# Rows paced by the weight units, and half of the second pass's convolution taken off VectorE

### Which function is being tuned?

```python
a = rmsnorm(h, norm_mix_g)
zc, zq, zk, zv, zg = split(a @ w_in)
# branch C: GLU, causal depthwise convolution of 31 taps, LayerNorm, SiLU, pointwise product
u = zc_a * sigmoid(zc_gate)
y_conv = silu(layernorm(depthwise_conv(u, dw_w) + dw_b)) @ w_conv_out
# branch A: banded attention, 16 heads, a sink per head
p = exp(s - m)
p = p / (sum(p) + exp(sink - m))
y_attn = (p @ v) @ w_attn_out
h = h + (sigmoid(g_conv) * y_conv + sigmoid(g_attn) * y_attn) @ w_out
# expert layer: 8 heads, 16 of 16384 experts each, so 128 rows of peer_u and 128 of peer_v per token
q = rmsnorm(h, norm_ffn_g) @ w_q
idx, gates = top 16 by product keys, softmax
hid = einsum("tkd,td->tk", peer_u[idx], xn)
h = h + einsum("tk,tkd->td", gelu(hid) * gates, peer_v[idx])
out = rmsnorm(h, final_norm_g)
```

### Which lines change?

- Rows are rationed: the model clock gives `until` 2.5 rows for each weight unit's time, with at most seven saved up. The model clock itself is longer: `VISIT_US` per visit, and `late` for all that follows.
- In the second pass, channel pairs 1 and 3 (four of eight chunks of 128 channels) are convolved by ScalarE, which makes the products, and GpSimd, which adds them. The additions sit in GpSimd's queue among the row gathers, up to four before a gather. Each mix step of the first branch makes 16 products on ScalarE.
- The softmax numerators are scaled on ScalarE, in four instructions, and `norm` on VectorE comes ahead of `score`.
- Block 1's expert choice no longer waits for block 0's `peer_u` rows: `tops` has two copies, and only block 0's eight heads must have been chosen.

```diff
--- before
+++ after
 VP = 4
 DG = 4
 HG = 4
-HEAD_STEPS = 14
+ROWS_PER_UNIT = 2.5
+POOL_PAIRS = (1, 3)
+TAPS_PER_MIX = 16
+ADDS_PER_ROW = 4
+VISIT_US = 0.6
 SLOPES = [float(np.float32(np.power(np.float32(2.0), np.float32(-8.0 * (h + 1) / NQ)))) for h in range(NQ)]
 
 GROUPS = ((0,), (1, 2, 3))
 ...
         iota16i = sumi[:, :].bitcast(I32)
         g2b = cut(O, 0, D)
         diag = cut(O, D, DG, P)
+        pool_acc, pool_tap = cut(M, 3072, 2, t3), cut(A, 14 * t3, 2, t3)
         gfin, fjunk = cut(A, 0, D), cut(A, D, D)
         g1T, g2T = vecs[:, 0:16], vecs[:, 40:56]
         cbT, lgT, lbT = vecs[:, 16:24], vecs[:, 24:32], vecs[:, 32:40]
 ...
                 g, bi = of_block(m)
                 return g.h[:, bi, :]
 
+            used = 0
+            budget = 0.0
+            upto = 0.0
+
             def u_row(m, n):
+                nonlocal used
+                used += 1
                 s, before = row_slot(m, 0, n)
                 v.wait_ge(gathered[s], 16 * (before + 1))
                 v.scalar_tensor_tensor(out=ring[:, s, :], in0=ring[:, s, :], scalar=1.0, in1=xy, op0=ALU.mult, op1=ALU.mult,
                                        accum_out=hid[:, n:n + 1]).then_inc(slot_used[s], 1)
 
             def v_row(m, n, last):
+                nonlocal used
+                used += 1
                 s, before = row_slot(m, 1, n)
                 v.wait_ge(gathered[s], 16 * (before + 1))
                 if last is None:
 ...
                 for h in range(PH):
                     if m == 0 and h + 1 < PH:
                         choose(0, h + 1)
+                        heads_of_0 = h + 2
                         if h + 1 == PH - 1:
                             gate_shift(0)
                             aside("gexp", 0)
 ...
 
             def until(t):
 
-                nonlocal turns
+                nonlocal turns, budget, upto
+                budget = min(budget, float(RING)) + max(0.0, ROWS_PER_UNIT * (t - upto) / g2.unit_us)
+                upto = max(upto, t)
                 while clock < t:
                     turns += 1
-                    if (turns % 5 and step_taps()) or step_rows() or step_taps():
+                    before = used
+                    if (turns % 5 and step_taps()) or (budget > 0 and step_rows()) or step_taps():
+                        budget -= used - before
                         continue
                     break
 
 ...
                         v.wait_ge(glu_done, CC * g.n + c + 1)
                         v.wait_ge(halo_done, g.n + 1)
                     if n:
-                        v.wait_ge(conv_step, g.n * (2 * TAPS * 4) + it * 2 * TAPS + n - 1)
-                    elif it:
-                        v.wait_ge(conv_step, g.n * (2 * TAPS * 4) + it * 2 * TAPS)
+                        v.wait_ge(conv_step, base + n - 1)
+                    elif base:
+                        v.wait_ge(conv_step, base)
                     if k == 0:
                         v.tensor_scalar(g.acc[:, j, :], src, w, cbT[:, c:c + 1], ALU.mult, ALU.add).then_inc(conv_step, 1)
                     else:
                         v.scalar_tensor_tensor(out=g.uT[:, c, 0:g.t] if k == TAPS - 1 else g.acc[:, j, :], in0=src, scalar=w,
                                                in1=g.acc[:, j, :], op0=ALU.mult, op1=ALU.add).then_inc(conv_step, 1)
-                    yield (g.t + 100) / 960
+                    yield (g.t + 205) / 960
 
             def all_taps(g, done):
                 for it in range(4):
+                    if g.n and it in POOL_PAIRS:
+                        continue
                     while not done[it]:
                         yield BLOCKED
                     yield from conv(g, it)
 ...
                 v.tensor_tensor(s_sub, sinks[:, HG * hg:HG * (hg + 1)], s_max, ALU.subtract).then_inc(negmax_ready, 1)
 
             def norm(g, i):
-                lo, b = P if g.blocks[i // 4] == 0 else 0, i % 2
+                b = i % 2
                 s_sum, s_exp, s_inv = soft[:, b, 2, :], soft[:, b, 4, :], soft[:, b, 5, :]
                 v.wait_ge(exp_done, g.heads0 + i + 1)
                 attn.did(v.tensor_tensor(s_inv, s_sum, s_exp, ALU.add))
                 attn.wait()
-                attn.did(v.reciprocal(s_inv, s_inv))
-                attn.wait()
-                v.tensor_tensor(g.Sc[:, b, :, lo:], g.Sc[:, b, :, lo:],
-                                s_inv.unsqueeze(2).to_broadcast([P, HG, 2 * P - lo]), ALU.mult).then_inc(p_ready, 1)
+                v.reciprocal(s_inv, s_inv).then_inc(inv_ready, 1)
 
             def glu(g, it, b):
                 v.wait_ge(*ready[("a", g.n, it, b)])
 ...
             def layer_norm(g, part):
                 c0 = CC * g.n
                 if part == 0:
-                    v.wait_ge(conv_step, (g.n + 1) * (2 * TAPS * 4))
+                    v.wait_ge(conv_step, 2 * TAPS * (6 if g.n else 4))
+                    if g.n:
+                        v.wait_ge(tap_added, 4 * (TAPS - 1))
                     for c in range(1, CC):
                         if c > 1:
                             sums.wait()
 ...
                         lns.did(v.tensor_tensor(g.uT[:, c, 0:g.t], g.uT[:, c, 0:g.t], g.rstd, ALU.mult))
 
             def products(g, branch, it):
+                if g.n and (branch, it) == (0, 7):
+                    v.wait_ge(tap_added, 4 * (TAPS - 1))
                 for j in range(2):
                     v.wait_ge(free[j], turn[("gate", g.n, branch, it, j)] + 1)
                     v.wait_ge(*ready[("branch", g.n, branch, it, j)])
 ...
                         v.sem_inc(mix_done, 1)
 
             def dense(g):
-                nonlocal here, taps, clock, chosen
+                nonlocal here, taps, clock, chosen, upto
                 here = ("q",)
-                us, fast = g.unit_us, g.t / 960 + 0.16
+                us, fast, late = g.unit_us, g.t / 960 + 0.2, 0.0
                 glu_ok = [False] * 4
                 taps = all_taps(g, glu_ok)
-                clock = 0.0
+                clock = upto = 0.0
                 if g.n == 0:
                     v.memset(g.uT[:, :, 0:PAD], 0.0).then_inc(halo_done, 1)
                 until(U_GLU * us)
-                per = us / g.visits
+                per = us / g.visits + VISIT_US * g.n
                 for w in range(visits_of(g)):
                     here = ("glu", w)
                     t = U_GLU * us + (w + 1) * per
 ...
                         dense_op(t, fast)
                         if b == 1:
                             glu_ok[u // 4] = True
+                            used_at[("glu", u // 4)] = used
+                    if w % PER_V == QK_V and 1 <= w // PER_V <= 4 * g.nb:
+                        until(t)
+                        norm(g, w // PER_V - 1)
+                        dense_op(t, 0.6)
                     said = visit(g, w)
                     if said is not None and said[0] == "qk":
                         until(t)
                         score(g, said[1])
                         dense_op(t, 4.2)
-                    if w % PER_V == QK_V and 1 <= w // PER_V <= 4 * g.nb:
-                        until(t)
-                        norm(g, w // PER_V - 1)
-                        dense_op(t, 1.8)
                 if g.n == 0:
                     v.wait_ge(glu_done, CC)
                     v.tensor_copy(g2.uT[:, :, 0:PAD], g.uT[:, :, g.t:g.t + PAD]).then_inc(halo_done, 1)
+                late = visits_of(g) * per - 16 * us
                 for branch in range(2):
                     u = (U_A, U_B)[branch]
                     if branch:
                         while taps is not None:
                             step_taps()
+                        used_at[("norm",)] = used
                         layer_norm(g, 0)
                         clock += 7 * fast
                     for what, it in MIX_ORDER:
                         here = ("mix", branch, what, it)
                         u += 2 if what == "gate" else 1
                         if branch and (what, it) == ("gate", 0):
-                            until(u * us - 0.6 * us)
+                            until(late + u * us - 0.6 * us)
                             layer_norm(g, 1)
                             dense_op(0, 8 * fast)
                         elif branch and (what, it) == ("gate", 1):
-                            until(u * us - 0.6 * us)
+                            until(late + u * us - 0.6 * us)
                             layer_norm(g, 2)
-                            dense_op(u * us - 0.6 * us, 8 * fast + g.t / 150)
+                            dense_op(late + u * us - 0.6 * us, 8 * fast + g.t / 150)
+                            late += us * 0.6
                         elif what == "branch":
-                            until(u * us)
+                            until(late + u * us)
                             products(g, branch, it)
-                            dense_op(u * us, (4 if branch else 2) * fast)
```

(86 more changed lines are left out.)

### Where does the old version spend its time?

One profiled execution on the slowest core, in us unless ns is written; L12 is line 12 of the kernel. 1 busy time (PEld: TensorE's weight loads), 2 busy tenths in 40 slices (PEclk: granted clock), 3 DMA queues, 4 the chain that ended last, 5 costly groups with the idle time before them and its releaser, 6 DMA issues.

```text
span 3669.9 us, 23325 instructions
## 1 busy us (share of the span) xinstructions
PE 2170.4 (59%) x8363; PEld 1372.9 (37%) x8363; DVE 2809.8 (77%) x3528; ACT 266.3 (7%) x597; POOL 972.2 (26%) x1032
## 2 busy tenths in 40 slices
PE   8989988999999688899000265500026550003565
PEld 8988855655555357765000022200012220001221
DVE  2711394678987858766999988899998889998776
ACT  2120101320020000010000000000000000000000
POOL 0000031011222323200333333333333334333332
PEclk9999999999999898999555577755557775556777
DMA  8887896558889999952799999999999999999998
GB/s 284 270 297 241 277 393 257 173 206 294 301 311 407 417 360 416 398 210 69 323 428 427 427 427 428 427 411 427 427 418 427 427 427 416 427 427 428 427 427 342
DMA packets 371602, 1314.54 MB, mean 358 GB/s; under 512 B 20208, under 2 KB 237600, under 8 KB 238624
## 3 DMA queue, kind: packets, MB, share of 16 engines
q0 software_dynamic: 147456, 1073.81, 70.3%
q1 hardware_dynamic: 224032, 239.25, 19.8%
HBM read 1308.79 MB, written 4.19 MB: 358 GB/s over the span
## 4 chain that ended last, share of the span: by engine, by line
PE 45%; DMA 36%; DVE 14%; issue 2%; POOL 1%; ACT 1%; another core or an unknown queue 1%; DVEq 0%; POOLq 0%; SPq 0%; ACTq 0%
PE PS L326 33%; DMA ring<-in_peer_u,idx 17%; DMA ring<-in_peer_v,idx 14%; DVE ring L690 8%; PE PS L543 6%; PE PS L465 4%; DVE PS L701 3%; DMA raw<-in_w_out 2%; DMA raw<-in_w_in 1%; POOL ring L1281 1%; DMA B<-in_x 1%; PE PS L309 1%; DMA raw<-in_peer_w_q 0%; PE PS L368 0%
## 5 line engine op out<-in xcount | busy, mean ns | idle before, releaser
L543 PE MATMUL PS<-ring,O 128*128 128x512 f32 x768 | 557.7, 893 | 1359.8 <-DMA ring<-in_peer_v,idx 1359.8
L690 DVE SCALAR_TENSOR_TENSOR ring<-ring,PS 128x2048 f32<-128x2048 f32 x512 | 1160.5, 2285 | 52.1 <-DMA ring<-in_peer_u,idx 32.7
L701 DVE SCALAR_TENSOR_TENSOR PS<-ring,hact,PS 128x2048 f32<-128x2048 f32 x412 | 970.2, 2355 | 200.6 <-DMA ring<-in_peer_v,idx 144.0
L1281 POOL DMA_INDIRECT ring<-in_peer_u,idx x512 | 491.8, 960 | 1746.1 <-DVE ring L690 1210.5
L543 PEld LDWEIGHTS PS<-ring,O 128*128 128x128 f32 x768 | 213.5, 292 | 1703.3 <-DMA ring<-in_peer_v,idx 1442.2
L1281 POOL DMA_INDIRECT ring<-in_peer_v,idx x512 | 479.4, 936 | 922.0 <-DVE PS L701 427.2
L326 PE MATMUL PS<-B,raw 128*128 128x384 f32 x1856 | 621.3, 494 | 38.1 <-DMA raw<-in_w_in 37.0
L326 PEld LDWEIGHTS PS<-B,raw 128*128 128x128 f32 x1856 | 353.9, 193 | 287.5 <-DMA raw<-in_w_in 39.7
L326 PE MATMUL PS<-ring,raw 128*128 128x128 f32 x2880 | 335.3, 279 | 11.6 <-DMA raw<-in_peer_w_q 5.2
L326 PEld LDWEIGHTS PS<-ring,raw 128*128 128x128 f32 x2880 | 331.5, 196 | 14.1 <-DMA raw<-in_peer_w_q 5.3
L465 PE MATMUL PS<-raw,A 128*128 128x256 f32 x768 | 179.4, 398 | 31.7 <-DMA raw<-in_w_out 20.1
(11 more groups left out here) (217 smaller groups left out, 1190.3 us busy)
## 6 DMA issues: line engine op xcount, KB each, us to landing
raw<-in_w_in SPq DMA_DIRECT2D x116, 1024.0 KB, 6.3
raw<-in_w_out SPq DMA_DIRECT2D x32, 1024.0 KB, 7.9
raw<-in_peer_w_q SPq DMA_DIRECT2D x32, 1024.0 KB, 5.5
raw<-in_w_attn_out SPq DMA_DIRECT2D x16, 1024.0 KB, 6.3
raw<-in_w_conv_out SPq DMA_DIRECT2D x16, 1024.0 KB, 7.9
ring<-in_peer_u,idx POOLq DMA_INDIRECT x512, 14.5
ring<-in_peer_v,idx POOLq DMA_INDIRECT x512, 12.4
A<-in_x SPq DMA_DIRECT2D x3, 1024.0 KB, 9.7
```

Of the source, the lines that this page charges most:

```text
L543: ins = pe.matmul(PS[:, b, :], diag[:, j % DG, :], ring[:, s, b * 512:(b + 1) * 512], start=j == 0, stop=j == HK // VP - 1)
L690: v.scalar_tensor_tensor(out=ring[:, s, :], in0=ring[:, s, :], scalar=1.0, in1=xy, op0=ALU.mult, op1=ALU.mult, accum_out=hid[:, n:n + 1]). ...
L701: v.scalar_tensor_tensor(out=xy, in0=ring[:, s, :], scalar=hact[:, n:n + 1], in1=xy, op0=ALU.mult, op1=ALU.add).then_inc(slot_used[s], 1)
L1281: pool.indirect_dma_start(ring[:, s, :], None, table[0], bass.IndirectOffsetOnAxis(idx[:, m, n:n + 1], 0)).then_inc(gathered[s], 16)
```

### How long did it take before?

| | |
|---|---|
| time, median of 3 runs | 3669.18 us (3668.69 to 3675.72) |
| profiled execution, its own time | 3671.65 us |
| span of the profile | 3669.9 us |
| TensorE matmul busy | 2170.4 us (59%) |
| VectorE busy | 2809.8 us (77%) |
| ScalarE busy | 266.3 us (7%) |
| GpSimd busy | 972.2 us (26%) |
| moved by DMA | 1314.54 MB, 358 GB/s over the span |
| TensorE granted clock, mean | 0.785 |

### What did the forecast say?

DMA engines were taken to bound blocks 1 to 3, and TensorE the second dense pass, except late, where row gathers crowd out weights. 3669 - 85 (fewer waits) - 44 (earlier rows) + 20 (additions) = 3560 us, range 3480 to 3645 us.

### Did it help?

The edit cost 1.8% of the run time.

The changed kernel took 3738.22 us (median of four runs, 3735.52 to 3739.51) against 3670.98 us for the kernel before in the same comparison: a ratio of 1.018, interval 1.0164 to 1.0196. It is 67 us slower, where 3560 us had been forecast.

The account below looks back on a forecast made before the run.

Parts of the forecast that it names:

- The picture of two stages: Blocks 1 to 3: 768 rows at the DMA engines' pace, 1881 us, untouched; before that, TensorE mostly paces the second dense pass.
- the charge of 20 us for the additions in GpSimd's in-order queue: Second dense pass: gathers behind additions wait for ScalarE's product, and that for a gate of TensorE; 20 us lost.
- A rival of the prediction: Eight mix steps: additions hold gathers, VectorE is late, TensorE waits 160 us in all; ends at 3700 us; chance of slower 0.09.
- 18 rows in the idle end of the dense pass, worth -44 us: End of second dense pass: block 1's choice comes free of block 0, so some 18 rows are used there, 44 us gained.
- The gain of 85 us from fewer gathers against the weights: Out projection: rows rationed at 2.5 per unit compete less with weights; 85 of 111 us of waits go.
- the rival for the 97.5 us: First branch's mix, additions-later run: additions and products cost by their work; time within 20 us of 3738 us; no chance given.
- the taps were mostly off the path: VectorE, second dense pass: 76 us of taps taken off are mostly not on the path, making room for earlier rows.

### Why was the prediction wrong?

The prediction was 3560 us, and the kernel took 3738.22 us. The picture of two stages held: from block 1's input on, 768 rows take the same time in both kernels, 1912.4 us before and 1914.0 us after, at a DMA share of 1.01 over 600 us. What failed is the sum for the stage ahead of it. It had 20 us for the added work, -44 us for earlier rows and -85 us for fewer gathers; measured were +97.5, +44.0 and -85.0 us, and the rest is small.

- **The main cause of the slower time, and the first step that failed: the charge of 20 us for the additions in GpSimd's in-order queue.** The first branch's mix grew from 258.3 to 355.7 us, by 97.5. An addition waits for ScalarE's product, the product stands in ScalarE's queue behind the sigmoid of a gate, that sigmoid waits for VectorE's products of two mix steps before, VectorE has rows ahead of those products, and the rows' gathers stand behind the additions. From 800 to 1150 us VectorE waited 125.7 us for rows, ScalarE's sigmoids 129.7 us for VectorE, and TensorE 80.8 us for VectorE's products. With the additions put one mix step later in GpSimd's queue, and the order on the other engines the same, the stretch took 277.3 us and the kernel 3658.65 us, 79.6 us less and below the kernel before. With all taps back on VectorE the stretch took 258.3 us, as before the change. The charge followed the waits from the gather over the addition and the product to a gate of TensorE, and ended there. A rival of the prediction went further, with VectorE late at its products and TensorE waiting for it, and priced that at 160 us; but a slower kernel had a chance of 0.09. Neither had the wait that closes the ring, the sigmoid's for VectorE's products of two steps before.

- **The second step that failed, and the larger miss: 18 rows in the idle end of the dense pass, worth -44 us.** None was won. VectorE runs 9 `peer_v` rows from the end of the out projection to the end of the dense pass, 8 before. Instead 17 of block 0's rows, held back by the limit, were left behind the dense pass, and the stretch up to block 1's input grew by 44.0 us (202.5 to 246.5), 88 us from the forecast; without the limit it took 202.5 us. The prediction expected the room because block 1's choice no longer waits for block 0's `peer_u` rows. But that wait cost nothing before: those rows were used by 1143 us, and block 1's first choice comes at 1604 us. What keeps rows out is the model clock: a pair of units gives it 2 x 10.37 = 20.74 us, and the code books 12 x 3 x 0.29 + 1.4 = 11.84 us for the ranks and 8.9 us for the choice, 20.74 in all, so `until` finds no room between two pairs. The real VectorE is busy there for 110.36 of 172 us. With 0.5 us booked for the choice, 26 rows ran in that stretch and the kernel took 3693.26 us, 45.0 us less than the changed kernel. Block 1's input even came 71.4 us earlier; 29 us of that were lost behind it, where the last two choices still stood and the DMA engines were busy for 0.37 of 50 us.

- **The gain of 85 us from fewer gathers against the weights: right in size by luck.** The prediction took 85 of the 111 us of chain pieces that name `w_out` and the reloaded x. From the first matmul of the out projection to its end the fall was only 43.4 us (209.9 to 166.5): TensorE was idle there for 30.0 us (20.1 for `w_out`, 9.9 behind the reloaded x), and its matmuls took 398 ns in place of 379, at a mean granted clock of 0.91, a mix of its levels of 1.2 and 2.4 GHz, in place of 1.00. A piece of the chain that names a DMA is not idle time: in the piece of 44.76 us TensorE sat idle for 10.6 us and worked through other units for the rest. The other 41.6 us came from the second branch's mix, which was not in the sum: four waits of TensorE went, of 7.6 to 9.9 us, two of them named for `w_in`, and its matmuls ran faster. With the limit on rows lifted the two stretches took 423.3 us in place of 376.4, and the kernel 3769.64 us. So 47 us of the 85 are shown to be the limit's; which part of the change gave the other 38 is open.

- **Not foreseen: the layer norm, 8.6 us.** In the changed program block 0's GELU falls beside it. VectorE waits 17.7 us for the GELU, which stands in ScalarE's queue behind a gate's sigmoid, and then has rows ahead of the layer norm's next parts; TensorE waits 7.25 us for the result. Where the GELU falls elsewhere (the kernel before, all taps on VectorE, no limit on rows) the stretch takes 37.5 us, in the changed kernel and the two other variants 46.1 or 46.2.

- **A slower VectorE was the rival for the 97.5 us, and is the smaller part.** While the additions run, a tap on VectorE takes up to 4.7 us in place of 0.61: in the first branch's mix 40 taps took 37.7 us, some 13 us more than 40 x 0.61. In the kernel with the additions one step later 41 taps took 43.2 us, so even more was lost in this way, and the stretch was still 78 us shorter.

That the taps were mostly off the path, and that taking them off only makes room for earlier rows, was near right: VectorE's busy time fell by 58 us, and with the additions in their better place the kernel took 3658.65 us, against 3669.36 with all taps on VectorE. What the softmax scaling is worth was not measured alone.

The measured terms up to block 1's input add up to -2.9 + 97.5 + 8.6 - 41.6 - 43.4 + 44.0 = 62.2 us. The profiled spans differ by 3733.7 - 3669.9 = 63.8 us; the other 1.6 us lie behind it.

### What carries over to other kernels?

Before work is put into an in-order queue that also feeds another engine, follow the waits of its producer all the way round. If they come back to the engine that this queue feeds, the added work isn't priced by its duration but by how far ahead in the queue it stands: placed one step later, the same work cost 79.6 us less. A wait that is taken away is worth something only where the trace shows that somebody waited for it. A limit on early rows only pays if the rows it holds back find idle time later, and a model clock that books more than the engine uses hides such time: compare what it books with the busy time of that stage. And take a gain from the whole length of a stage, cut at the same instruction in both kernels, not from the pieces of the chain that name a DMA.

### What did the runs show of the hardware?

Beside GpSimd's additions, VectorE's instructions with two inputs from SBUF took longer, and the one whose second input is in PSUM did not. The groups of VectorE from 795 to 1151 us, first in the kernel with the additions one step later, then in the one with all taps back:

```profile
L705 DVE SCALAR_TENSOR_TENSOR ring<-ring,PS 128x2048 f32<-128x2048 f32 x64 | 144.2, 2284 | 35.8 <-DMA ring<-in_peer_u,idx 34.8
...
L877 DVE SCALAR_TENSOR_TENSOR M<-U,vecs,M 128x384 f32<-128x384 f32 x41 | 43.2, 1110 | 0.3
...
L667 DVE TENSOR_TENSOR pick<-pick,top 128x512 f32<-128x512 f32 x3 | 5.8, 1945 | 0.1
```

```profile
L705 DVE SCALAR_TENSOR_TENSOR ring<-ring,PS 128x2048 f32<-128x2048 f32 x64 | 144.7, 2283 | 0.1
L877 DVE SCALAR_TENSOR_TENSOR M<-U,vecs,M 128x384 f32<-128x384 f32 x156 | 86.2, 615 | 0.8
```

The tap (two inputs from SBUF) went from 615 to 1110 ns in the mean, the choice's product to 1945 ns (691 in the changed kernel's mix, 692 before), and the `peer_u` row, which reads the input row from PSUM, stayed at 2284 ns beside 2283. The timeline of the kernel with the additions one step later shows how long one is held:

```profile
954.02 4.44 DVE L659 TENSOR_SCALAR sump<-sumi 128x16 uint32<-128x16 uint32 x1
954.53 3.90 POOL L1336 TENSOR_TENSOR M<-A,M 128x384 f32<-128x384 f32 x4
...
959.55 4.45 DVE L667 TENSOR_TENSOR pick<-pick,top 128x512 f32<-128x512 f32 x1
959.56 3.89 POOL L1336 TENSOR_TENSOR M<-A,M 128x384 f32<-128x384 f32 x4
```

The product waits out a whole run of four additions, not one of them, and ends 0.55 us behind it. So does a shift with a single input from SBUF (L659), which takes 0.17 us when no addition runs.

The Trainium skill, page "SBUF — State Buffer", section "Who interferes with whom", states that a VectorE instruction with two SBUF inputs contends with a GpSimd instruction that reads SBUF, and that one with at most one SBUF input doesn't, outside the two-port modes. The rows of the two-input instructions and of the `peer_u` row above agree; which mode the shift ran in no row here shows.

An addition of 128x384 float32 took GpSimd 1010 ns in the mean, where VectorE's whole tap, product and sum, takes 613 ns.
